# Weight slots in memory: one run of 8 KB a partition, or two runs of 4 KB, in an encoder block on eight cores

## The chip, the cores and the metric

The kernel runs on the eight cores of one Trainium2 chip. Every core runs the same program on its own 64 of the 512 tokens and reads its own copy of all the weights. Nothing passes between the cores. The time is that of the slowest core, in device microseconds (us). Five engines work side by side in a core: TensorE (PE: matrix products; its weight loads stand apart as PEld), VectorE (DVE), ScalarE (ACT), GpSimd (POOL) and SyncE (SP). Sixteen DMA engines fill the on-chip memory. SP, ACT and POOL hand them transfers, each by a queue of its own (q1 is SP's, q10 ACT's, q0 POOL's).

## The reference

All numbers are 32-bit floats; D is 2048, there is one layer, and the feed-forward width is 5632. `rope` (rotary positions), the convolution and the masks are left out here.

```python
mod = silu(c) @ w_ada + b_ada                    # 2048 x 12288: six vectors of 2048
sh1, sc1, gt1, sh2, sc2, gt2 = split(mod, 6)
h = rmsnorm(x, g_norm1) * (1 + sc1) + sh1
proj = h @ w_in                                  # 2048 x 5648: q, k, v, o, gates, attention q, k, v
m_out = sigmoid(o) * layernorm(mlstm(q, k, v) + flipped mlstm) * g      # four heads of 256
a_out = rmsnorm(windowed attention, g)                                  # eight heads of 128
x = x + gt1 * (concat(m_out, a_out) @ w_out)     # 2048 x 2048
h = rmsnorm(x, g_norm2) * (1 + sc2) + sh2
x = x + gt2 * ((silu(h @ w_gate) * (h @ w_up)) @ w_down)                # 2048 x 5632 (twice), 5632 x 2048
return rmsnorm(x, g_final)
```

## The kernel before

The host lays every weight matrix out as **slots** of 128 partitions x 2048 floats (1 MiB); a partition's 8 KB are one run in memory. On the chip a slot fills one buffer of the same shape. There are three arrays of slots:

- `w_ada`, 96 slots. POOL loads them (line 382, `ada_load`) into three buffers `araw`, one slot at a time as DVE has used up the slot before in that buffer (`ada_acc`). DVE multiplies each by entries of silu(c) and adds it up in `acc` (lines 739 and 752). The first 32 of them give the shift and scale of the first norm, and nothing can be projected before those are there.
- `w_proj`, 46 slots. SP loads them (line 360) into five buffers `raw`. The first eight hold 6 KB a partition (the k columns of three heads). PE uses them as they are (lines 1186, 1207, 1222, 1236, 1240). SP waits for `w_used`, which PE raises.
- `w_split`, 148 slots: the output projection and the feed-forward part. SP loads them in the same loop, first into the five `raw`, and into the three `araw` too as soon as POOL is done with these. For each, ACT copies the slot into `w_hi` in a rounded form (line 600), DVE takes the rest, slot minus `w_hi`, into `w_lo` (line 1008), and PE multiplies by both (line 1388). SP loads a buffer anew as soon as DVE is done with it (`lo_ok`, line 357). So up to eight slots are on their way or in work.

The order of all this is written out by hand, engine by engine. SP's queue holds the weight slots in their order of use and little else: `x` at the start, `xw` (2.5 MB) after the eighth slot, the four stores of the output at the end. ACT issues the small constants.

By time the program has three parts. Until some 150 us the first 32 slots of `w_ada` come in with `x`, `xw` and the eight short slots. From there to some 507 us PE projects and does the recurrent part and the attention, while POOL brings most of the other `w_ada` slots for use later. From then to some 1005 us the 148 `w_split` slots pass through ACT, DVE and PE.

Of the kernel before, what the change touches and what calls it, by code (L numbers as in the profile page):

```python
# [16 lines left out]
P = 128  # L17
# [15 lines left out]
CH = 512  # L33
# [9 lines left out]
SLOT = 2048  # L43


COL_Q, COL_K, COL_V, COL_O = 0, 1024, 2048, 3072
# [10 lines left out]
EARLY = EARLY_HEADS * HD  # L57
NK = 2 * QUARTERS
# [7 lines left out]
NPROJ = NK + 2 * len(GROUPS)  # L66
# [9 lines left out]
NSPLIT = len(SPLIT)  # L76
# [15 lines left out]
RAWS, ADAS, PARTS = 5, 3, 4  # L92
# [5 lines left out]
BUF = [s % RAWS for s in range(FF0)] + [FF_ORDER[(s - FF0) % len(FF_ORDER)] for s in range(FF0, NPROJ + NSPLIT)]  # L98
# [49 lines left out]
def program(nc, a):  # L148
    ctx = ExitStack()
    with ctx:  # L150
# [40 lines left out]
        wbuf = raw + araw  # L191
# [73 lines left out]
        def sem(name):  # L265
            return ctx.enter_context(nc.semaphore(name))

        misc_ps = sem("misc_ps")
        w_ld = [sem(f"w_ld{i}") for i in range(RAWS + ADAS)]
        ada_ld = [sem(f"ada_ld{i}") for i in range(ADAS)]  # L270
# [61 lines left out]
        def group_done(i):  # L332

            return w_used, NK + 2 * i + 2
# [7 lines left out]
        @block.sync  # L342
        def _(sp):
            for tb in range(TB):
                sp.dma_start(xn[:, tb, :], a["x"][tb * P:(tb + 1) * P, :]).then_inc(x_ld[tb], 16)
            for s in range(NPROJ + NSPLIT):

                if s < RAWS:
                    sp.wait_ge(ada_acc, W_AFTER[s])
                else:  # L350
                    o = BUF_BEFORE[s]
                    if o is None:
                        sp.wait_ge(ada_acc, N_ADA)
                    elif o < NPROJ:
                        sp.wait_ge(w_used, o + 1)
                    else:
                        sp.wait_ge(lo_ok, o - NPROJ + 1)
                src = a["w_proj"][s] if s < NPROJ else a["w_split"][s - NPROJ]
                n = 2 * EARLY if s < NK else SLOT
                sp.dma_start(wbuf[BUF[s]][:, 0:n], src[:, 0:n]).then_inc(w_ld[BUF[s]], 16)  # L360
                if s == NK - 1:

                    sp.dma_start(hw[:], a["xw"]).then_inc(xw_ld, 16)

            for i in range(4):
                sp.wait_ge(y0_ok if i < 2 else y1_ok, i % 2 + 1)
                sp.dma_start(a["out"][:, i * CH:(i + 1) * CH], gt1b[0:OWN, i * CH:(i + 1) * CH]).then_inc(out_st, 16)
            sp.wait_ge(out_st, 64)


        @block.gpsimd
        def _(pool):
            ch = Chain(pool, pool_chain)

            def ada_load(n):
                if n >= ADAS:
                    pool.wait_ge(ada_acc, n - ADAS + 1)
                g, k = ADA_STEPS[n - ADA1] if n >= ADA1 else (0, 0)
                dst = araw[n % ADAS]
                if k < KT:  # L380
                    row = n if n < ADA1 else ADA1 + g * KT + k
                    pool.dma_start(dst[:], a["w_ada"][row]).then_inc(ada_ld[n % ADAS], 16)  # L382
                else:
                    pool.dma_start(dst[0:1, :], a["b_gate"][g - 2:g - 1, :]).then_inc(ada_ld[n % ADAS], 16)

            for n in range(ADAS):
                ada_load(n)
            ch.link(pool.memset(ident[:], 0.0))
            pool.affine_select(out=ident[:], in_=ident[:], compare_op=ALU.not_equal, fill=1.0, base=0,
                               pattern=[[-1, P]], channel_multiplier=1).then_inc(consts_ok, 1)  # L390
            ch.link(pool.memset(fold2[:], 0.0))
            ch.link(pool.affine_select(out=fold2[:], in_=fold2[:], compare_op=ALU.not_equal, fill=1.0, base=0,
                                       pattern=[[-1, OWN]], channel_multiplier=1))
            pool.affine_select(out=fold2[:], in_=fold2[:], compare_op=ALU.not_equal, fill=1.0, base=-OWN,
                               pattern=[[-1, OWN]], channel_multiplier=1).then_inc(consts_ok, 1)

            ch.link(pool.memset(rot_m[:], 0.0))
            ch.link(pool.affine_select(out=rot_m[:], in_=rot_m[:], compare_op=ALU.not_equal, fill=-1.0, base=-AD // 2,
                                       pattern=[[-1, P]], channel_multiplier=1))
            pool.affine_select(out=rot_m[:], in_=rot_m[:], compare_op=ALU.not_equal, fill=1.0, base=AD // 2,  # L400
                               pattern=[[-1, P]], channel_multiplier=1).then_inc(consts_ok, 1)
            pool.memset(ones[:], 1.0).then_inc(consts_ok, 1)
            pool.memset(halfpi, np.pi / 2).then_inc(consts_ok, 1)
            ch.link(pool.memset(halfneg[:], -0.5))

            for tb in range(TB):
                pool.wait_ge(msx_ok, tb + 1)
                pool.tensor_tensor(rsx[:, tb:tb + 1], rsx[:, tb:tb + 1], halfneg[:, 0:1], ALU.pow).then_inc(rsx_ok, 1)
                ada_load(ADAS + tb)
            for n in range(ADAS + TB, XW_AT):  # L410
                ada_load(n)

            pool.wait_ge(xw_ld, 16)
            pool.wait_ge(rsw_ok, 1)
            for k in range(4):
                part = hw[:, 4 * k:4 * k + 4, :]
                pool.tensor_tensor(part, part, rsw[:].unsqueeze(1).broadcast_to([P, 4, WIN]), ALU.mult).then_inc(xw_ok, 1)
                ada_load(XW_AT + k)
            for n in range(XW_AT + 4, TRI_AT):
                ada_load(n)  # L420

            pool.wait_ge(*group_done(G0["k"]))
            for d in range(2):
                sign = 1 - 2 * d
                ch.link(pool.memset(tri[d][:], 1.0))
                ch.link(pool.affine_select(out=tri[d][:], in_=tri[d][:], compare_op=ALU.is_ge, fill=0.0, base=0,
                                           pattern=[[-P * sign, TB], [sign, S]], channel_multiplier=-sign))
                first = cst[:, C_TR + TB * d:C_TR + TB * (d + 1)].unsqueeze(2).broadcast_to([P, TB, S])
                pool.tensor_tensor(tri[d][:], tri[d][:], first, ALU.subtract).then_inc(tri_ok, 1)
            for n in range(TRI_AT, N_ADA):  # L430
                ada_load(n)

            def own_rms(i):
                pool.wait_ge(xms_ok, i + 1)
                pool.tensor_tensor(rs1[0:OWN, i:i + 1], rs1[0:OWN, i:i + 1], halfneg[0:OWN, 0:1], ALU.pow)\  # L435
                    .then_inc(xrs_ok, 1)

            own_rms(0)
            own_rms(1)
# [1128 lines left out]
```

## Time and profile before

| what | value |
|---|---|
| time, median of 3 runs | 1028.62 us (1021.23, 1028.62, 1052.19) |
| profiled execution, span of the slowest core (core 0) | 1029.1 us, which is its time in this metric |
| spans of the eight cores in it | 1006.8 to 1029.1 us |
| busy, share of the span | PE 76%, DVE 68%, ACT 39%, POOL 9% |
| DMA | 312.57 MB on core 0, mean 304 GB/s |
| DMA packets | 44,223 on core 0 |
| chain that ended last | PE 38%, DMA 37%, DVE 12%, ACT 6%, issue 6% |

Two views need a word. In the DMA view a packet is one run of memory that one DMA engine moves, or one short write by which an engine tells that its part of a transfer is done; a queue's share is the time that its packets took, as a share of the time of all 16 engines. In the chain of waits, a piece that is called DMA lasts from the issue of a transfer to its landing, so it holds the time that the transfer stood in the queue behind others.

### The profile page before, as it was taken

The page shows a single profiled execution, that of the slowest core. Times are in us where ns is not written, and L with a number is a line of the kernel's source. Part 1 is how long each engine was busy: PE and PEld are TensorE (multiplying, and loading weights), DVE is VectorE, ACT ScalarE, POOL GpSimd, SP SyncE. Part 2 cuts the span into 40 slices and gives each one's busy share as a digit, 9 for nine tenths or more (in the row PEclk, how much of TensorE's full clock was granted, in tenths as well). Part 3 has the DMA queues.
Part 4 walks back from the last instruction along what each step waited for, and adds up shares of the span by engine and source line. Part 5 has one row for each costly group of instructions (what it writes and reads, how often), then busy time and mean ns, then how long its engine had stood idle before and what let it go on. Part 6 is the DMA issues. An engine that isn't in the chain of part 4 may idle for free.

```text
span 1029.1 us, 9226 instructions; the slowest of 8 cores (1006.8 to 1029.1 us)
## 1 busy us (share of the span) xinstructions
PE 787.1 (76%) x2910; PEld 497.8 (48%) x2910; DVE 703.1 (68%) x625; ACT 402.6 (39%) x392; POOL 89.1 (9%) x129
## 2 busy tenths in 40 slices
PE   0547759899999999889856748979677676776675
PEld 0423324335546555468534526656455454555452
DVE  2475748664969265668468866977777777777784
ACT  2710000320100011143144556867666666666573
POOL 2101105111441000101000000000000000000000
PEclk9969779988887789899978878999999999999998
DMA  9999998999869979987989997999999999999990
GB/s 275 304 315 275 277 327 283 289 324 301 289 189 321 335 247 329 346 283 239 313 289 335 332 358 242 319 339 342 325 338 339 338 331 339 343 326 341 336 354 23
DMA packets 44223, 312.57 MB, mean 304 GB/s; under 512 B 4976, under 2 KB 5648, under 8 KB 7312
## 3 DMA queue, kind: packets, MB, share of 16 engines
q1 hardware_dynamic: 28976, 208.68, 60.6%
q0 software_dynamic: 13888, 100.69, 30.1%
q10 hardware_dynamic: 1312, 2.62, 1.0%
q8 instruction: 24, 0.39, 0.1%
q14 instruction: 23, 0.19, 0.1%
HBM read 311.45 MB, written 0.52 MB: 303 GB/s over the span
## 4 chain that ended last, share of the span: by engine, by line
PE 38%; DMA 37%; DVE 12%; ACT 6%; issue 6%; DVEq 0%; ACTq 0%; POOL 0%; SPq 0%; POOLq 0%
DMA raw<-w_split 21%; PE ps L1222 11%; DMA araw<-w_ada 9%; DVE w_lo L1008 6%; PE ps L1207 5%; PE ps L1186 4%; ACT w_hi L600 4%; DMA araw<-w_split 4%; PE ps L1388 4%; PE ps L1372 3%; DVE acc L739 2%; PE ps L1240 2%; DMA widx<-widx 1%; PE ps L1236 1%; PE ps L1320 1%
## 5 line engine op out<-in xcount | busy, mean ns | idle before, releaser
L1008 DVE TENSOR_TENSOR w_lo<-raw,w_hi 128x2048 fp32r<-128x2048 f32 x96 | 218.8, 2290 | 78.7 <-ACT w_hi L600 78.6
L1388 PE MATMUL ps<-w_hi,cat 128*128 128x512 f32 x416 | 176.3, 424 | 89.9 <-DVE w_lo L1008 82.5
L600 ACT ACTIVATE w_hi<-raw 128x2048 fp32r<-128x2048 f32 x96 | 182.8, 1912 | 116.9 <-DMA raw<-w_split 101.8
L752 DVE SCALAR_TENSOR_TENSOR acc<-araw,csil,acc 128x2048 f32<-128x2048 f32 x60 | 145.6, 2427 | 75.7 <-DMA araw<-w_ada 74.1
L1388 PE MATMUL ps<-w_lo,cat 128*128 128x512 f32 x416 | 168.6, 405 | 0.0
L1388 PEld LDWEIGHTS ps<-w_hi,cat 128*128 128x128 f32 x416 | 81.3, 196 | 137.9 <-issue 123.0
L1008 DVE TENSOR_TENSOR w_lo<-araw,w_hi 128x2048 fp32r<-128x2048 f32 x51 | 116.5, 2291 | 27.2 <-ACT w_hi L600 26.8
L739 DVE SCALAR_TENSOR_TENSOR acc<-araw,csil,acc 128x1024 f32<-128x1024 f32 x60 | 84.4, 1406 | 50.9 <-DMA araw<-w_ada 46.8
L1186 PE MATMUL ps<-hT,raw 128*128 128x512 f32 x192 | 92.0, 643 | 33.7 <-DVE hT L807 33.7
L600 ACT ACTIVATE w_hi<-araw 128x2048 fp32r<-128x2048 f32 x51 | 97.1, 1912 | 42.4 <-DMA araw<-w_split 42.3
L1222 PE MATMUL ps<-raw,hw 128*64 128x256 f32 (+1 forms) x384 | 99.7, 427 | 0.9 <-DMA raw<-w_proj 0.9
L1388 PE MATMUL ps<-w_hi,acat 128*128 128x512 f32 x172 | 73.3, 426 | 24.1 <-DVE w_lo L1008 22.9
L382 POOL DMA_DIRECT2D araw<-w_ada x96 | 51.8, 540 | 437.0 <-DVE acc L752 307.6
L1388 PEld LDWEIGHTS ps<-w_lo,cat 128*128 128x128 f32 x416 | 81.6, 196 | 15.0 <-issue 0.2
L1186 PEld LDWEIGHTS ps<-hT,raw 128*128 128x128 f32 x192 | 39.5, 208 | 83.2 <-issue 83.2
L1222 PEld LDWEIGHTS ps<-raw,hw 128*64 128x64 f32 (+1 forms) x384 | 58.9, 156 | 41.9 <-issue 12.0
L1388 PE MATMUL ps<-w_lo,acat 128*128 128x512 f32 x172 | 69.2, 402 | 0.0
L1388 PEld LDWEIGHTS ps<-w_hi,acat 128*128 128x128 f32 x172 | 33.3, 193 | 42.9 <-issue 36.8
L485 ACT ACTIVATE hw<-hw,mod 128x320 f32<-128x320 f32 x16 | 8.8, 639 | 103.0 <-DVE mod L801 103.0
L435 POOL TENSOR_TENSOR tiny<-tiny,halfneg 64x1 f32<-64x1 f32 x2 | 1.1, 554 | 454.6 <-DVE tiny L1059 454.6
L1142 PE MATMUL ps<-ident,xn 128*128 128x128 f32 x64 | 11.5, 363 | 37.5 <-ACT xn L457 33.2
L1222 PE MATMUL ps<-raw,ph 128*64 128x256 f32 x128 | 30.7, 401 | 8.6 <-ACT hm L636 8.4
(261 smaller groups left out, 780.7 us busy)
## 6 DMA issues: line engine op xcount, KB each, us to landing
raw<-w_split SPq DMA_DIRECT2D x97, 1024.0 KB, 20.1
araw<-w_ada POOLq DMA_DIRECT2D x96, 1024.0 KB, 11.3
araw<-w_split SPq DMA_DIRECT2D x51, 1024.0 KB, 20.3
raw<-w_proj SPq DMA_DIRECT2D x38, 1024.0 KB, 12.7
raw<-w_proj SPq DMA_DIRECT2D x8, 768.0 KB, 11.5
xn<-x SPq DMA_DIRECT2D x4, 1024.0 KB, 17.6
hw<-xw SPq DMA_DIRECT2D x1, 2560.0 KB, 22.1
xown<-x_own ACTq DMA_DIRECT2D x1, 512.0 KB, 11.0
```

Of the source, the lines that this page charges most:

```text
L382: pool.dma_start(dst[:], a["w_ada"][row]).then_inc(ada_ld[n % ADAS], 16)
L600: A(w_hi[z % PARTS][:], wbuf[BUF[s]][:], ACT.Copy).then_inc(hi_ok, 1)
L739: ins = V.scalar_tensor_tensor(out=dst, in0=part, scalar=c, in1=dst, op0=ALU.mult, op1=ALU.add)
L752: V.scalar_tensor_tensor(out=dst[:], in0=src[:], scalar=csil[:, k:k + 1], in1=dst[:], op0=ALU.mult, op1=ALU.add).then_inc(ada_acc, 1)
L1008: V.tensor_tensor(w_lo[z % PARTS][:], wbuf[BUF[s]][:], w_hi[z % PARTS][:].bitcast(F32), ALU.subtract)\
L1142: last = pe.transpose(b[:, k * P:(k + 1) * P], xn[:, tb, (4 * q + k) * P:(4 * q + k + 1) * P], ident[:])
L1186: last = pe.matmul(ps[f][:], w[:, k, f * P:(f + 1) * P], hT[:, kt, :], start=(kt == 0), stop=(kt == KT - 1))
L1207: last = pe.matmul(ps[2 * (i % 2) + f][:, 0:n], w[:, k, f * P:(f + 1) * P], moving(kt), start=(kt == 0), stop=(kt == KT - 1))
L1222: last = pe.matmul(ps[2 * (i % 2)][0:n, 0:256], tokens(kt), w[:, k, :], start=(kt == 0), stop=(kt == KT - 1))
L1240: last = pe.matmul(ps[2 * (i % 2) + t][:, 0:256], hw[:, kt, t * P:(t + 1) * P], w[:, k, :], start=(kt == 0), stop=(kt == KT - 1))
L1372: last = pe.matmul(b[:, 0:256], xn[:, j, kt * P:(kt + 1) * P], pT[:, j, :], start=(j == 0), stop=(j == TB - 1))
L1388: last = pe.matmul(bk[:, 0:CH], stat, w[z % PARTS][:, part], start=(first and k == 0 and w is w_hi), stop=(last_ and k == len(lhs) - 1 and ...
```

## The change

The host stores each slot of the three arrays as two halves, each 128 rows of 4 KB, one half after the other. A partition's first 4 KB lie in the first half, its second 4 KB in the second, 512 KB further on. A slot is still loaded by one DMA, into the same buffer in the same order of floats; its source is now read as 128 partitions x 2 halves x 1024 floats. The eight short slots have two runs of 3 KB a partition in place of one of 6 KB. The order of instructions on the five engines is the same, the waits too; only the shape of 290 DMAs differs.

```diff
@@ SP's loop over the slots
                 src = a["w_proj"][s] if s < NPROJ else a["w_split"][s - NPROJ]
-                n = 2 * EARLY if s < NK else SLOT
-                sp.dma_start(wbuf[BUF[s]][:, 0:n], src[:, 0:n]).then_inc(w_ld[BUF[s]], 16)
+                n = EARLY if s < NK else SLOT // 2
+                dst = wbuf[BUF[s]][:, 0:2 * n].rearrange("p (h c) -> p h c", h=2)
+                sp.dma_start(dst, src[:, :, 0:n].transpose([1, 0, 2])).then_inc(w_ld[BUF[s]], 16)
@@ ada_load, on POOL
-                    pool.dma_start(dst[:], a["w_ada"][row]).then_inc(ada_ld[n % ADAS], 16)
+                    pool.dma_start(dst[:].rearrange("p (h c) -> p h c", h=2), a["w_ada"][row].transpose([1, 0, 2]))\
+                        .then_inc(ada_ld[n % ADAS], 16)
@@ the host's layout
+    def halves(m):
+
+        return m.reshape(P, 2, SLOT // 2).transpose(1, 0, 2)
+
-    w_proj = np.zeros((NPROJ, P, SLOT), f)
+    w_proj = np.zeros((NPROJ, 2, P, SLOT // 2), f)
...
-            w_proj[NK + 2 * i + h] = part.reshape(8, P, 256).transpose(1, 0, 2).reshape(P, SLOT)
-    w_split = np.empty((NSPLIT, P, SLOT), f)
+            w_proj[NK + 2 * i + h] = halves(part.reshape(8, P, 256).transpose(1, 0, 2).reshape(P, SLOT))
+    w_split = np.empty((NSPLIT, 2, P, SLOT // 2), f)
...
+    w_ada_s = np.ascontiguousarray(w_ada_s.reshape(-1, P, 2, SLOT // 2).transpose(0, 2, 1, 3))
```

## Rows read from the trace of the kernel before

**Rows 1.** The page, its slices: DMA share in tenths, GB/s, 40 slices of 25.7 us.
```profile
DMA  9999998999869979987989997999999999999990
GB/s 275 304 315 275 277 327 283 289 324 301 289 189 321 335 247 329 346 283 239 313 289 335 332 358 242 319 339 342 325 338 339 338 331 339 343 326 341 336 354 23
DMA packets 44223, 312.57 MB, mean 304 GB/s; under 512 B 4976, under 2 KB 5648, under 8 KB 7312
```

**Rows 2.** Stretches: start:end, length, busy us by engine (instructions), clock, DMA share, GB/s.
```profile
core 0: us, PE busy (x) PEld busy (x) DVE busy (x) ACT busy (x) POOL busy (x), PEclk, DMA share, GB/s
0.00:150.00 150.00, 74.65 (x232) 40.68 (x232) 78.03 (x95) 28.78 (x35) 20.43 (x48) 0.87 0.95 294
150.00:507.00 357.00, 341.03 (x1198) 196.57 (x1199) 236.04 (x294) 59.24 (x124) 63.95 (x72) 0.87 0.89 292
507.00:1005.00 498.00, 357.78 (x1442) 254.25 (x1440) 377.94 (x220) 308.37 (x219) 4.23 (x8) 0.94 0.97 328
```

**Rows 3.** The chain of waits from 745 to 850 us: start us, length us, what.
```profile
748.82 21.00 DMA raw<-w_split
...
769.90 1.92 ACT w_hi L600
...
771.92 2.30 DVE w_lo L1008
...
774.28 20.44 DMA raw<-w_split
...
799.19 19.93 DMA raw<-w_split
...
823.59 21.19 DMA raw<-w_split
...
849.24 21.80 DMA raw<-w_split
```

**Rows 4.** The whole chain: the pieces between which the last stage turns DMA-paced.
```profile
507.43 15.53 DMA raw<-w_split
...
550.02 11.51 DMA araw<-w_ada
...
564.61 9.72 DMA araw<-b_gate
...
669.68 18.49 DMA raw<-w_split
```

**Rows 5.** DMA view, core 0, 700 to 950 us: SP's queue: packets, MB, share of 16 engines.
```profile
q1 hardware_dynamic: 11510, 83.81, 99.7%
```

**Rows 6.** DMA view, core 0, 992 to 1000 us.
```profile
q1 hardware_dynamic: 470, 3.40, 100.8%
```

**Rows 7.** Stretches of 8 us, core 0, then core 1; columns as in Rows 2.
```profile
976.00:984.00 8.00, 6.52 (x32) 4.93 (x30) 6.63 (x4) 5.26 (x6) 0.00 (x0) 1.00 0.99 341
992.00:1000.00 8.00, 6.55 (x31) 4.62 (x29) 7.30 (x5) 5.92 (x4) 0.00 (x0) 1.00 1.01 425
...
core 1: us, PE busy (x) PEld busy (x) DVE busy (x) ACT busy (x) POOL busy (x), PEclk, DMA share, GB/s
976.00:984.00 8.00, 6.00 (x34) 4.87 (x33) 7.09 (x4) 5.36 (x4) 0.00 (x0) 1.00 0.99 342
992.00:1000.00 8.00, 6.32 (x23) 3.68 (x22) 6.49 (x6) 4.11 (x5) 0.00 (x0) 1.00 0.02 7
```

**Rows 8.** DMA view, core 0, 37 to 46 us: POOL's and ACT's queues.
```profile
q0 software_dynamic: 274, 1.99, 64.6%
q10 hardware_dynamic: 145, 0.17, 7.3%
```

**Rows 9.** Waits, engine waited for: us in total, times, longest us.
```profile
SPq L357 <- DVE w_lo L1008: 401.1, 138, 14.6
...
POOL araw L382 <- DVE acc L752: 307.6, 54, 30.6
...
POOL araw L382 <- DVE acc L739: 114.9, 28, 10.8
```

**Rows 10.** DMA issues by line: duration ns min/median/max of the issue, first and last start.
```profile
L360 SPq DMA_DIRECT2D raw<-w_split x97: 327/328/386, 503.6 to 987.9; - x97
...
L382 POOL DMA_DIRECT2D araw<-w_ada x96: 527/527/703, 1.6 to 559.0; - x96
...
L384 POOL DMA_DIRECT2D araw<-b_gate x2: 499/502/505, 448.8 to 564.6; - x2
```

More of the change, by code:

```diff
@@ L1509 @@
         np.asarray(v)[0] for v in (x, c, positions, w_ada, b_ada, w_in, w_conv, w_out, w_gate, w_up, w_down))
-    w_proj = np.zeros((NPROJ, P, SLOT), f)
+    def halves(m):
+        return m.reshape(P, 2, SLOT // 2).transpose(1, 0, 2)
+    w_proj = np.zeros((NPROJ, 2, P, SLOT // 2), f)
     for s in range(NK):
-        part = w_in[2 * s * P:(2 * s + 2) * P, COL_K:COL_K + EARLY]
-        w_proj[s, :, 0:2 * EARLY] = part.reshape(2, P, EARLY).transpose(1, 0, 2).reshape(P, 2 * EARLY)
+        w_proj[s, :, :, 0:EARLY] = w_in[2 * s * P:(2 * s + 2) * P, COL_K:COL_K + EARLY].reshape(2, P, EARLY)
     for i, (_, c0) in enumerate(GROUPS):
@@ L1522 @@
             kt = (k + 8) % KT
-            w_split[z] = w_out[kt * P:(kt + 1) * P]
+            w_split[z] = halves(w_out[kt * P:(kt + 1) * P])
         elif kind == "down":
-            w_split[z] = w_down[j * CH + k * P:j * CH + (k + 1) * P]
+            w_split[z] = halves(w_down[j * CH + k * P:j * CH + (k + 1) * P])
         else:
             w = w_gate if kind == "gate" else w_up
-            w_split[z] = w[k * 512:(k + 1) * 512, j * CH:(j + 1) * CH].reshape(4, P, CH).transpose(1, 0, 2).reshape(P, SLOT)
+            part = w[k * 512:(k + 1) * 512, j * CH:(j + 1) * CH]
+            w_split[z] = halves(part.reshape(4, P, CH).transpose(1, 0, 2).reshape(P, SLOT))
     first = w_ada[:, 0:2 * D].reshape(KT // 2, 2, P, 2, QUARTERS, CH).transpose(4, 0, 2, 1, 3, 5).reshape(ADA1, P, SLOT)
     w_ada_s = np.concatenate([first] + [w_ada[:, g * D:(g + 1) * D].reshape(KT, P, D) for g in ADA])
+    w_ada_s = np.ascontiguousarray(w_ada_s.reshape(-1, P, 2, SLOT // 2).transpose(0, 2, 1, 3))
     w_gates = np.ascontiguousarray(w_in[:, COL_G:COL_G + GATES].reshape(KT, P, GATES).transpose(1, 0, 2))
```

## The prediction

> **What bounds the kernel now.** I read the DMA slices of the page first. The DMA engines are nine tenths busy or more in most of the 40 slices, and the mean is 304 GB/s for 312.57 MB [rows 1]: this kernel mostly waits for memory, and a change of the run length touches nearly every byte. Then I cut the span at the places where the chain of waits changes its kind [rows 2]. There are three stretches.
>
> From 0 to 150 us DMA is 0.95 busy at 294 GB/s and no compute engine is busy for more than 78 of the 150 us. From 150 to 507 us PE is busy for 341 of 357 us; here PE sets the pace, and DMA at 0.89 has room. From 507 to 1005 us DMA is 0.97 busy at 328 GB/s, and no engine is busy for more than 378 of 498 us.
>
> In the last stretch the chain is a loop [rows 3]: a slot is issued, lands some 21 us later, takes 1.92 us on ACT and 2.30 us on DVE, and so frees the buffer for the next issue. From 748.82 to 849.24 us four rounds pass, 25.1 us each. A round is eight slots (eight buffers), 8.39 MB, so 334 GB/s. DVE's work in a round is 8 x 2.30 = 18.4 us, so DVE would take over as the bound only if DMA were a quarter faster. The loop stands unbroken from 669.68 us; between 507 and there the chain has three long DMA pieces (15.53, 11.51 and 9.72 us) among other work [rows 4].
>
> How long is the DMA-paced time? The first stretch counts 0.95 x 150 = 142 us, the loop 1005 - 670 = 335 us, and of the 163 us between I take half, 81 us; the bounds for that part are the 37 us of the three pieces and all 163. Together 558 us (514 to 640). **One per cent of DMA rate is worth 5.6 us.** Two per cent of the time, 20.6 us, about what a measurement of this kernel can tell from no change, takes 3.7% of rate.
>
> **What sets the DMA rate.** Two rows decide the argument. Between 700 and 950 us SP's queue alone fills the engines: 83.81 MB in runs of 8 KB are 10,231 runs, and 99.7% of 16 engines x 250 us are 3,988 us, so a run takes 390 ns [rows 5]. Between 992 and 1000 us the same core moves 3.40 MB, 415 runs, in 100.8% of 16 x 8 us: 311 ns a run [rows 6]. What is different there? Core 1 has finished loading: 7 GB/s, while core 0 goes from 341 to 425 GB/s; 16 us earlier both stood at 341 and 342 [rows 7]. So two cores share a memory that gives them some 336 GB/s each, and a DMA engine by itself could do a quarter more. Out of 390 ns, 79 ns are waiting for the shared memory.
>
> **The change part by part.** It removes and moves no instruction and no wait, and the bytes are the same. It doubles the runs of 290 DMAs: 290 x 128 = 37,120 packets more on the 44,223 of [rows 1].
>
> 1. *The price of one run more.* No row shows 4 KB runs. The nearest are runs of 1 to 2 KB beside runs of 8 KB. From 37 to 46 us ACT's queue moves 0.17 MB in 145 packets in 7.3% of 16 x 9 us: 72 ns for 1,172 bytes on the mean. POOL's queue in the same stretch moves 1.99 MB, 243 runs, in 64.6%: 383 ns for 8,192 bytes [rows 8]. A straight line through both gives 0.0443 ns a byte and 20 ns a run beside the bytes; two runs of 4 KB are then 403 ns against 383. So the price lies between 0 and 20 ns for each 8 KB. With the partner loading, an engine has 79 ns of waiting in every 8 KB, four times that price. If the shared memory is the bound, the extra engine time is taken out of that waiting. I take 0. Its cover is the partner's load; without it (the last 8 us of core 0) 20 ns on 311 is 6%, half a microsecond. The Trainium skill speaks against the change here: the page "DMA: Bandwidth & Descriptors", section "Why small descriptors are slow (HBM only)", has a fixed cost of about 3 cycles a packet beside one cycle for each 32 bytes. That would be 262 cycles against 259 for 8 KB, 1.2%, and by it alone the time would be 1029 + 6.4 = 1035 us, if an engine's own time set the pace; the 390 ns beside the 311 say that it doesn't.
>
> 2. *How well the shared memory serves the shorter runs.* An engine now goes back and forth between two places 512 KB apart. No row shows this. Bounds: below, the 20 ns unhidden, 20/390 = 5.1% less rate, 28 us more. Above, the fastest slice of the page, 358 GB/s against 336 [rows 1], 6.5% more rate, 558 x (1 - 336/358) = 34 us less. The nearest row is the pair's own steady rate, with the same bytes and the same engines. I take 0.
>
> 3. *The issue.* SP's issue of a slot is 0.33 us and POOL's 0.53 us [rows 10]. POOL's issue of one row of 8 KB takes 0.50 us, so 128 runs cost it hardly more than one, and 256 should not either: 0; if it doubled, 0.53 us would stand ahead of each of the first 32 `w_ada` slots, of which three are on their way at once, some 6 us at most. SP's queue is 7 slots deep in the loop, and it waits for DVE 401 us in all [rows 9]; another 0.33 us there is covered by transfers in flight: 0. POOL too waits for DVE, 308 and 115 us.
>
> 4. *The middle stretch.* PE paces it; DMA at 0.89 can lose 5% and still end in time. 0.
>
> The sum is 0 on the profiled 1029.1 us. That execution lies 0.5 us above the median of the runs (1028.62), the lower two of which have 1024.9 as their mean. **Forecast: 1027 us**, no change.
>
> **The rivals.**
>
> *The memory serves 4 KB runs better, faster.* Place: the shared memory, in the first and last stretch. For it: an engine alone does 425 GB/s, so the memory's order of service is all that holds the pair at 336, and that is what the change touches; a slice of 358 shows that more can pass. Against it: the rate of the pair is very steady, 325 to 343 in eleven slices running, as under a ceiling [rows 1]. Price: half of the way to 358 is 347 GB/s, 17.7 us; all of the way 34 us; so 994 to 1010, say 1002 us. The Trainium skill, in "DMA: Bandwidth & Descriptors", section "iDMA fabric", has a table that bears on it: load streams of 1 MiB DMAs in 4 KiB rows on both cores of a pair reached about 702 GB/s in total, 351 each; by that figure the time would be about 1004 us. No run here shows it yet.
>
> *Each run has its price and nothing hides it, slower.* Place: the same loop. If the 79 ns are a delay that comes with the bytes whatever the engine asks for (and not a shared ceiling that gives back what the engine doesn't use), 20 ns come on top: 410 ns for 8 KB, 320 GB/s, 28 us more, 1056 us; with 12 ns it would be 1044. It decides from about 14 ns on (3.7% of 390). For it: in [rows 8], with the partner at work, the short runs got fewer bytes a nanosecond (16.2 against 21.4). Against it: those are small constants, some of them one row sent to all partitions.
>
> *The change doesn't do what it says.* If the runs are put together again on the way, the packets stay at 44,223 and the time too. The two halves lie 512 KB apart, so a read can't be one run; I give this no chance of its own.
>
> **How the numbers follow.** No change 0.46, better service 0.35, price not hidden 0.19. A part of each rival is too small to be told from no change, and a little of the forecast strays over the 2%: faster by over 2% 0.33, within 2% 0.48, slower by over 2% 0.19. Range 1000 to 1050: it leaves out the better half of the faster rival's 994 to 1010 in part, and the far end of the slower one. The forecast's own range is 1016 to 1037.
>
> **What would show it.** Packets: 81,343 on core 0, if a packet is still a run; MB the same. The rate from 700 to 950 us is the test: 336 GB/s (195 ns for 4 KB) by the forecast, 347 or more (189 ns or less) by the faster rival, 320 (205 ns) by the slower. Where the partner has stopped, 425 GB/s should fall to 16 x 8,192/331 = 396 if a run costs 20 ns, and stay if it costs nothing. The stretch that PE paces should stay 357 us long, POOL's issue near 0.53 us. The prediction is wrong if the pair's rate moves by more than 3.7%, or if a stretch other than the DMA-paced ones moves.

## The result

The changed kernel takes 1036.47 us (median of 4 runs, 1031.12 to 1040.36), the kernel before 1024.92 us beside it. The ratio is 1.0131, with a 95% interval of 1.008 to 1.0181: some 13 us slower. Ratios are of undisturbed executions alone (in a disturbed one the cores of a die show a lower clock and a longer span), which leaves out one of the kernel before, of 1052.19 us, and further on the stage times of two kernels. The time is inside the range I gave, but it is not the "no change" that I forecast: the interval leaves out 1.

The profiled execution has a span of 1032.1 us on core 3, its slowest. The slices of the page, which answer to [rows 1]:

```profile
DMA  8999899899949999969989998999999999999991
GB/s 280 279 285 311 276 323 295 273 315 311 321 159 304 342 328 334 323 237 284 323 278 336 319 313 271 344 320 343 325 340 325 336 321 342 320 338 326 332 335 47
DMA packets 81343, 312.57 MB, mean 303 GB/s; under 512 B 4976, under 2 KB 5648, under 8 KB 80528
```

The packets are the 81,343 that were forecast, the bytes are the same. The engines are as busy as before, and in the last slices they move 320 to 343 GB/s. The stretches (columns as in [rows 2]):

```profile
0.00:150.00 150.00, 77.35 (x232) 43.06 (x232) 76.02 (x91) 28.90 (x35) 26.70 (x47) 0.81 0.93 291
150.00:507.00 357.00, 317.43 (x1214) 184.61 (x1214) 238.60 (x300) 59.00 (x124) 76.17 (x74) 0.94 0.91 296
507.00:1005.00 498.00, 354.99 (x1410) 254.00 (x1410) 372.63 (x214) 304.26 (x217) 4.65 (x7) 0.93 0.99 325
```

In the last stretch DMA is busier than before, 0.99 against 0.97, and moves less, 325 against 328 GB/s. The middle stretch holds a surprise: PE is busy for 317 us, not 341, at a granted clock of 0.94 in place of 0.87 (means of the stretch). There is idle time on PE, and the chain of waits shows what filled it (start us, length us, what):

```profile
345.87 21.18 DMA raw<-w_proj
...
370.92 24.09 DMA raw<-w_proj
...
411.86 13.26 DMA araw<-w_ada
```

So the stretch that I called PE's is partly DMA's. That is not the change's doing: other cores of the same execution of the kernel before show it too. Core 3 there, the same stretch:

```profile
150.00:507.00 357.00, 320.62 (x1229) 188.11 (x1228) 237.14 (x297) 62.72 (x128) 64.33 (x73) 0.93 0.91 303
```

Of its chain from 150 to 507 us 23.1% are transfers into `araw` from `w_ada` and 4.0% transfers from `w_proj`. Core 0, on which [rows 2] were read, has the chain on PE there.

Now the test that I had named, the rate from 700 to 950 us, SP's queue, as in [rows 5]:

```profile
q1 hardware_dynamic: 21498, 82.88, 100.1%
```

82.88 MB are 20,234 runs of 4 KB in 1.001 x 16 x 250 us = 4,004 us: 198 ns a run, 396 ns for 8 KB, where [rows 5] have 390. And core 5 where its partner has stopped, 993 to 1001 us, as in [rows 6]:

```profile
q1 hardware_dynamic: 853, 3.29, 101.4%
```

803 runs in 129.8 us: 162 ns, 323 ns for 8 KB, against 311. An engine alone pays 12 ns for the second run, and beside its partner it still pays 6 of them in these two rows. (Two other such windows agree for the engine alone: 311 ns in the kernel before, and 324 in one with w_split alone in halves. Means over all cores follow for the engine beside its partner.)

The issues (duration ns min/median/max, as in [rows 10]):

```profile
L361 SPq DMA_DIRECT2D raw<-w_split x97: 367/368/2461, 499.9 to 992.0; - x97
L361 SPq DMA_DIRECT2D araw<-w_split x51: 367/1093/4458, 579.1 to 989.3; - x51
...
L383 POOL DMA_DIRECT2D araw<-w_ada x96: 713/713/855, 1.6 to 556.2; - x96
```

POOL's issue has grown from 0.53 to 0.71 us, SP's from 0.33 to 0.37, and many of SP's last much longer: SP is held in the issue.

One part of the program became shorter, and the prediction had not looked at it. POOL ends with an instruction called DRAIN; the program ends only after it. Before, then after (duration ns min/median/max, first and last start us):

```profile
L150 POOLq DRAIN  x1: 8659/8659/8659, 1020.2 to 1020.2; - x1
L150 POOLq DRAIN  x1: 3927/3927/3927, 1025.8 to 1025.8; - x1
```

Before, it outlasts everything else, by 2.5 us; after, it doesn't. From the end of the last `w_lo` to the end of the program the cores of the kernel before take 19.3 us, those of the changed kernel 16.8 (one of them 17.2). In every kernel below with halves in `w_ada`, all of it or a part, the drain lasts 3.9 us or less and the end comes these 2.5 us sooner; in every kernel without, it lasts 8.4 to 8.7 us. Why it depends on that, no run here shows.

### The profile page after: what moved, and what is told of

Same layout as the page of the kernel before. It is cut to its first block, busy times and chain, and to the rows that moved or that the text cites. A ratio compares the mean times of both kernels' runs of the same rounds, so it can differ in the third digit from the quotient of the medians.

```text
span 1032.1 us, 9226 instructions; the slowest of 8 cores (1016.2 to 1032.1 us)
## 1 busy us (share of the span) xinstructions
PE 767.2 (74%) x2910; PEld 490.6 (48%) x2910; DVE 703.2 (68%) x625; ACT 402.4 (39%) x392; POOL 108.1 (10%) x129
## 2 busy tenths in 40 slices
DMA packets 81343, 312.57 MB, mean 303 GB/s; under 512 B 4976, under 2 KB 5648, under 8 KB 80528
## 4 chain that ended last, share of the span: by engine, by line
DMA 54%; PE 16%; DVE 15%; issue 7%; ACT 5%; POOL 2%; DVEq 0%; ACTq 0%; POOLq 0%; SPq 0%
DMA araw<-w_split 24%; DMA araw<-w_ada 21%; DVE w_lo L1010 5%; PE ps L1224 5%; DMA raw<-w_proj 4%; ACT w_hi L602 4%; PE ps L1390 3%; DVE acc L754 3%; DMA raw<-w_split 3%; PE ps L1188 2%; DVE acc L741 2%; DMA araw<-b_gate 1%; PE ps L1265 1%; POOL tri L431 1%; PE ps L1398 1%
## 5 line engine op out<-in xcount | busy, mean ns | idle before, releaser
L1390 PE MATMUL ps<-w_hi,cat 128*128 128x512 f32 x416 | 179.3, 431 | 90.0 <-DVE w_lo L1010 82.3
L1390 PE MATMUL ps<-w_lo,cat 128*128 128x512 f32 x416 | 171.4, 412 | 0.0
L383 POOL DMA_DIRECT2D araw<-w_ada x96 | 69.1, 720 | 423.3 <-DVE acc L754 283.5
L1224 PE MATMUL ps<-raw,hw 128*64 128x256 f32 (+1 forms) x384 | 92.1, 401 | 9.4 <-DMA raw<-w_proj 9.1
L1390 PE MATMUL ps<-w_hi,acat 128*128 128x512 f32 x172 | 74.3, 432 | 26.3 <-DVE w_lo L1010 24.8
L1224 PEld LDWEIGHTS ps<-raw,hw 128*64 128x64 f32 (+1 forms) x384 | 55.0, 146 | 46.3 <-issue 21.0
L1390 PEld LDWEIGHTS ps<-w_lo,acat 128*128 128x128 f32 x172 | 34.1, 198 | 6.8 <-issue 0.5
## 6 DMA issues: line engine op xcount, KB each, us to landing
hw<-xw SPq DMA_DIRECT2D x1, 2560.0 KB, 20.5
```

Of the source, the lines that this page charges most:

```text
L383: pool.dma_start(dst[:].rearrange("p (h c) -> p h c", h=2), a["w_ada"][row].transpose([1, 0, 2]))\
L1224: last = pe.matmul(ps[2 * (i % 2)][0:n, 0:256], tokens(kt), w[:, k, :], start=(kt == 0), stop=(kt == KT - 1))
L1390: last = pe.matmul(bk[:, 0:CH], stat, w[z % PARTS][:, part], start=(first and k == 0 and w is w_hi), stop=(last_ and k == len(lhs) - 1 and ...
```

## The experiments

Three explanations stood at first. **Theory 1:** each run has a price on the DMA engine, and the shared memory doesn't hide it. **Theory 2:** the two places 512 KB apart make the memory slower. **Theory 3:** the loss is not in the loop of the last stretch but in POOL's longer issue and in slots that come late to PE.

The table has all runs. A kernel's time is that of its slowest core; since eight cores spread over some 20 us, I also give the mean core: the mean of the eight spans over the runs, less the same for the kernel before beside it. The last three columns are from one profile of each kernel, means over its eight cores of times in the timeline: when ACT's first w_hi starts (all ahead of the last stretch), from there to the end of the 16th w_lo, and from the 41st to the 148th w_lo (107 slots of the loop).

| kernel | ratio | 95% interval | mean core, us | first w_hi | to 16th | 107 slots |
|---|---|---|---|---|---|---|
| before | | | | 506.9 | 75.8 | 331.2 |
| before, again | 0.999 | 0.9935 to 1.0046 | +2.0 | 508.9 | 74.6 | 327.6 |
| the change (first runs) | 1.0131 | 1.008 to 1.0181 | | 511.3 | 76.1 | 335.7 |
| the change, again | 1.0141 | 1.0102 to 1.0181 | +13.8 | 515.1 | 76.2 | 336.7 |
| w_split only | 1.011 | 1.0073 to 1.0146 | +9.9 | 506.0 | 73.9 | 335.9 |
| w_ada only | 1.0127 | 1.0088 to 1.0165 | +8.7 | 515.8 | 80.1 | 327.2 |
| w_proj only | 0.9999 | 0.9972 to 1.0027 | +1.2 | 504.7 | 74.8 | 327.6 |
| w_ada and w_proj | 1.0076 | 1.0048 to 1.0105 | +9.0 | 509.3 | 79.5 | 328.1 |
| 4 KB runs side by side | 1.0205 | 1.016 to 1.0249 | +20.5 | 518.7 | 76.3 | 337.7 |
| quarters, 2 KB runs | 1.0553 | 1.0504 to 1.0601 | +52.9 | 531.3 | 77.6 | 352.5 |
| pairs, 16 KB runs | 1.0077 | 1.0047 to 1.0108 | +9.4 | 503.4 | 75.4 | 326.2 |
| POOL late, one memset | 1.0065 | 1.0002 to 1.0129 | +4.1 | | | |
| POOL late, two memsets | 1.0029 | 0.9976 to 1.0083 | +4.9 | 515.0 | 75.8 | 326.2 |
| first 32 of w_ada | 0.999 | 0.9936 to 1.0045 | +2.0 | 509.5 | 74.3 | 324.8 |
| other 64 of w_ada | 1.0082 | 1.0054 to 1.011 | +9.5 | 510.6 | 80.4 | 327.2 |
| POOL late for these 64 | 1.0029 | 1.001 to 1.0048 | +3.5 | | | |

The kernel before, run against itself, is off by 2.0 us on the mean core: what is not clear of that says nothing. The last column reads by itself: eight kernels with 8 KB runs in w_split have 324.8 to 331.2 us, 327.5 on the mean; four with 4 KB have 335.7 to 337.7, 336.5 on the mean. The loop loses 9 us. All times of kernels with halves in w_ada hold the 2.5 us gained at the end, so these kernels lose 2.5 us more on the way than the ratio and the mean core say.

### The whole change, and one array at a time

The whole change once more is the same kernel. For w_split alone, SP's loop is split by the kind of slot:

```diff
+                if s < NPROJ:
+                    n = 2 * EARLY if s < NK else SLOT
+                    sp.dma_start(wbuf[BUF[s]][:, 0:n], a["w_proj"][s][:, 0:n]).then_inc(w_ld[BUF[s]], 16)
+                else:
+                    dst = wbuf[BUF[s]][:].rearrange("p (h c) -> p h c", h=2)
+                    sp.dma_start(dst, a["w_split"][s - NPROJ].transpose([1, 0, 2])).then_inc(w_ld[BUF[s]], 16)
```

For w_ada alone only POOL's line has the change. What was expected of the whole:

> The whole change once more, as the yardstick for the parts that run beside it. All theories: ratio 1.013 (1.008 to 1.018), some 13 us. If it comes out under 1.005, the first result was partly a matter of the runs, and the parts are read against the smaller number.

Of w_split alone:

> Halves for the 148 slots of w_split alone; w_proj and w_ada as before. Theory 1 (each run has a price that the shared memory doesn't hide): the loop of the last stretch pays it, 1 to 1.6% of 335 to 500 us, so 4 to 8 us, ratio 1.004 to 1.008. Theory 2 (the memory is slower because an engine goes back and forth over 512 KB): the same here. Theory 3 (the loss is not in the loop but in what POOL issues and in late slots for PE): ratio 1.000 to 1.002.

Of w_ada alone:

> Halves for the 96 slots of w_ada alone, which POOL loads; POOL's issue becomes 0.71 us in place of 0.53. Theory 1: the first stretch pays 1 to 1.6% of 142 us, about 2 us, and the slots of w_proj that share the engines with it land a little later; ratio 1.002 to 1.004. Theory 3: most of the 13 us, ratio 1.007 to 1.012. Theory 2: as theory 1.

The whole came out at 1.0141, as before. w_split alone cost 1.1%: all of it in the loop (335.9 us for 107 slots), nothing ahead of it (506.0). That is theory 1's place, or theory 2's, with somewhat more than the 4 to 8 us expected. w_ada alone cost 1.27%, which theory 3 alone had expected. So two things are lost, and the parts, 9.9 and 8.7 us on the mean core, add up to more than the 13.8 of the whole. The 2.5 us gained at the end are in the whole and in w_ada alone, so the losses on the way are 9.9, 11.2 and 16.3 us. That needed an answer of its own (below).

### Is it the distance?

All slots in two runs of 4 KB, side by side with 256 bytes of filling between them, so that an engine walks straight on:

```diff
+        out = np.zeros((m.shape[0], P, 2, SLOT // 2 + 64), f)
+        out[:, :, :, 0:SLOT // 2] = m.reshape(-1, P, 2, SLOT // 2)
...
+                sp.dma_start(dst, src[:, :, 0:n]).then_inc(w_ld[BUF[s]], 16)
```

> All slots in two runs of 4 KB a partition, but the two lie side by side in memory, 256 bytes of filling between them, so that an engine walks on through memory as before. Theory 1 (the number of runs): as slow as the whole change, ratio 1.010 to 1.015. Theory 2 (the distance of 512 KB): ratio 1.000 to 1.004.

It is slower than the change, 1.0205, more than theory 1 had expected too, and its loop is as slow (337.7 us). So theory 2 falls: runs side by side are no faster than runs 512 KB apart. One reservation stays: here the rows start at multiples of 4,352 bytes, and if that costs something of its own in the loop, it would hide a gain by nearness. Why the kernel loses some 7 us more than the change on the mean core, most of it ahead of the loop (first w_hi at 518.7), is not known; whether it is the row starts was not tried.

### How much is a run?

Quarters: every slot as four parts of 128 rows of 2 KB, the change with 4 in place of 2. Pairs: the other way, the 132 feed-forward slots two by two, one DMA of 2 MB into neighbouring buffers, 16 KB a partition in one run.

```diff
+            for s in range(FF0, NPROJ + NSPLIT, 2):
...
+                    sp.wait_ge(lo_ok, max(o for o in before if o is not None) - NPROJ + 1)
+                sp.dma_start(pairbuf[BUF[s]][:], a["w_pair"][(s - FF0) // 2]).then_inc(w_ld[BUF[s]], 16)
```

> All slots as four parts of 128 rows of 2 KB. Three runs more for each 8 KB in place of one. Theory 1 (a price for each run): the last stretch loses three times as much rate, 700 to 950 us move 80.0 to 81.0 MB in place of 82.9 (before: 83.9 to 84.6); ratio 1.03 to 1.045; on POOL an issue takes about 1.1 us. Theory 2 (being in more than one place at a time costs, the number doesn't matter): as the whole change, 1.013 to 1.018.

> The other way: the 132 feed-forward slots are loaded two by two into neighbouring buffers, by one DMA of 2 MB with one run of 16 KB a partition; buffers come free in twos. Theory 1: half a run fewer for each 8 KB gives back half of what 4 KB cost in the last stretch: 700 to 950 us move 84.5 to 85.0 MB, 2 to 4 us gained, of which up to 2 are lost at the end, where the last pair lands at once; ratio 0.995 to 1.000. Theory 2: 8 KB runs have no price left to save, and the coarser buffers cost a little: 1.000 to 1.006.

The DMA view from 700 to 950 us, SP's queue, on one core of each (the slowest). Quarters:

```profile
q1 hardware_dynamic: 40040, 79.51, 97.9%
```

Side by side:

```profile
q1 hardware_dynamic: 21442, 82.65, 99.3%
```

w_split only:

```profile
q1 hardware_dynamic: 21431, 82.63, 99.9%
```

Before, again:

```profile
q1 hardware_dynamic: 11684, 85.08, 99.6%
```

Pairs:

```profile
q1 hardware_dynamic: 5875, 85.51, 99.7%
```

Worked out as above, 8 KB take 403 ns in four runs, 394 and 396 in two, 384 in one, 382 in half a run. (The short writes that tell of a DMA's end are in the share too; they take the same part in all.) One core is not much: over all eight cores of each kernel the means are 408 ns for quarters, 393 to 394 for the four kernels with 4 KB runs, 383 to 389 for the eight with 8 KB (385 on the mean), and 382 for pairs. In bytes that is 84.65 MB with 8 KB and 82.91 with 4 KB, 2.1% less. The price is there at every step: 6 ns for a run between a half and one, 8 to 9 between one and two, 7 between two and four. Theory 1 holds for the loop. Two things stay open. A rate 2.1% lower makes 107 slots 7 us longer, not the 9 of the table. And whether the price is the engine's own or the memory's for a shorter run, these runs don't separate; it is there for an engine alone too.

Quarters lost more than three times what the change did, 53 us against 14, and more than theory 1 had expected (1.03 to 1.045); their rate is below the 80 to 81 MB expected, and POOL's issue takes 0.75 us, not 1.1. The chain of its page has a new member, SP's own queue:

```profile
SPq 28%; DMA 27%; PE 24%; DVE 8%; issue 5%; ACT 4%; POOL 2%; DVEq 0%; ACTq 0%; POOLq 0%
```

and SP's issues show it (line, operation, count: duration ns min/median/max):

```profile
L361 SPq DMA_DIRECT2D raw<-w_split x97: 367/2795/8374, 518.3 to 1042.9; - x97
```

An issue is held 2.8 us in the median, near the 3.3 us that a slot takes at this rate, and the engines are no longer full (97.9%). With 4 KB the hold is there too, but the engines stay at 99 to 100%, so it costs nothing yet.

Pairs have the highest rate, 85.5 MB on the mean of the cores, as theory 1 says. But their 107 slots are only 1 us shorter than the mean of the 8 KB kernels, where I had expected 2 to 4, and one of these (324.8) is shorter still: what half a run saves is not clear of the spread. The ratio, 1.0077, is above what either theory had expected. They lose elsewhere: their first w_hi comes early (503.4), but from the 16th to the 41st w_lo they take 93.4 us where the kernel before takes 83.9. A likely cause is that two buffers have to be free at once where the loop begins; that was not tried apart. So 8 KB is not beaten here.

### What does w_ada lose?

Theory 3 said POOL's longer issue; theory A, formed now, says that the queues take turns by runs, so that short runs of one get a smaller part of the engines beside long runs of the other. Two kernels for A: halves for w_ada and w_proj together, and for w_proj alone (SP's line split as above, the other way).

> Halves for w_ada and for w_proj, w_split as before. Theory A (POOL's and SP's queues take turns by runs, so w_ada in short runs beside w_proj in long ones gets the smaller part of the engines): less slow than w_ada alone, ratio 1.003 to 1.007 in place of 1.013; the mean core some 4 us over that of before, which is what the whole change (13.8) leaves over w_split alone (9.9). Theory B (the runs' price and POOL's issue alone): as slow as w_ada alone or slower, 1.012 to 1.016.

> Halves for the 46 slots of w_proj alone. Theory A (turns by runs): w_ada, in runs twice as long, gets the larger part of the engines in the first stretch, where it sets the pace; ratio 0.994 to 0.999. Theory B (each run has its price): PE paces the middle stretch and covers it, ratio 1.000 to 1.003.

w_ada and w_proj together came to 1.0076, just above what theory A had expected, and on the mean core to 9.0 us, as much as w_ada alone: by times alone, A would fall. w_proj alone does nothing, 0.9999, which theory B had expected and A had not. The traces say more. From 338 to 352 us POOL loads w_ada and SP w_proj at once. Before, again (packets, MB, share):

```profile
q0 software_dynamic: 317, 2.33, 48.8%
q1 hardware_dynamic: 316, 2.31, 48.6%
```

Halves for w_ada and w_proj:

```profile
q0 software_dynamic: 601, 2.31, 50.2%
q1 hardware_dynamic: 600, 2.30, 49.5%
```

Halves for the last 64 of w_ada, w_proj in long runs (a kernel from below):

```profile
q1 hardware_dynamic: 412, 3.00, 61.7%
q0 software_dynamic: 411, 1.56, 37.5%
```

As many packets from the one queue as from the other; so with runs of unlike length POOL's queue gets 1.56 MB where SP's gets 3.00. It holds the other way round too. With w_proj alone in halves, from 340 to 348 us:

```profile
q0 software_dynamic: 229, 1.74, 60.9%
q1 hardware_dynamic: 230, 0.88, 36.8%
```

The counts are equal only while both queues have work: from 338 to 352 us this kernel has 289 packets of POOL's and 652 of SP's, as POOL's queue moves nothing before 339 us and after 349. That the queues take turns by runs is shown. What it does to the program stands in the waits from 390 to 432 us on core 0 (engine waited for: us, times, longest). Before, again:

```profile
DVE acc L752 <- DMA araw<-w_ada: 8.2, 1, 8.2
PE ps L1320 <- ACT q L560: 3.5, 1, 3.5
```

Halves for the last 64 of w_ada:

```profile
PE ps L1324 <- ACT q L564: 20.0, 1, 20.0
ACT L564 <- DVE scr L938: 16.9, 1, 16.9
DVE acc L756 <- DMA araw<-w_ada: 16.7, 3, 7.4
```

DVE has to add up its slots of w_ada before it comes to the convolution of q; the slots are late, ACT waits for DVE, PE's key scores wait for ACT. On the eight cores this wait of PE is 5.2 to 21.5 us here and 6.0 to 20.7 with all of w_ada in halves; it is 3.1 to 5.2 before, 3.1 to 4.4 with w_ada and w_proj in halves, and 3.1 to 6.8 with the whole change. So theory A is right about this wait. A part of it is made good later: with the last 64 in halves the first w_hi comes 2 to 4 us later than before, not the 5 to 9 expected. With w_ada and w_proj in halves the same thing comes back further on, where w_ada's last slots run beside w_split's long ones: from the first w_hi to the 16th w_lo that kernel takes 79.5 us, as do both others with w_ada alone short (80.1, 80.4), where before it is 75. With all three in halves it is 76. This is why the parts don't add up: w_ada alone has a loss by unlike runs that the whole has not.

### POOL's issue, and which slots

One memset (some 0.2 us) and the wait for it ahead of each of POOL's DMAs, runs of 8 KB everywhere; then two; then one, for the last 64 alone. And halves for the first 32 slots of w_ada alone, or the other 64 alone.

```diff
+                    for _ in range(1):
+                        ch.link(pool.memset(idle[:], 0.0))
                     pool.dma_start(dst[:], a["w_ada"][row]).then_inc(ada_ld[n % ADAS], 16)
```

```diff
+                    if n < ADA1:
+                        src = a["w_ada"][row].rearrange("(h q) (r c) -> (q r) h c", h=2, r=2)
+                        pool.dma_start(dst[:].rearrange("p (h c) -> p h c", h=2), src).then_inc(ada_ld[n % ADAS], 16)
```

> The kernel before, once more, so that its stages can be read from a second profile, on the chip of the runs beside it. Every theory: ratio 1.00 within its interval, 83.9 to 84.6 MB from 700 to 950 us.

> The kernel before, with one small memset on POOL (128 x 128, some 0.2 us, and the wait for it) ahead of each DMA of w_ada; runs of 8 KB everywhere. Theory I (w_ada in halves costs because POOL's issue takes 0.71 us in place of 0.53): some 9 us on the mean core as in w_ada alone, ratio 1.007 to 1.013. Theory R (it costs by the runs on the DMA engines): ratio 0.999 to 1.003.

> The same with two memsets. Theory I: twice as much, ratio 1.015 to 1.025. Theory R: 1.000 to 1.005.

> Halves for the first 32 slots of w_ada alone, those ahead of the projections; the other 64 and all else as before. If the cost of w_ada lies in the first stretch, where DMA paces: most of the 9 us, ratio 1.006 to 1.012. If it lies in the middle, where POOL loads beside SP's slots while PE paces: 1.000 to 1.004.

> Halves for the last 64 slots of w_ada alone, those that POOL loads while PE paces. If w_ada's cost lies there: ratio 1.006 to 1.012, the first w_hi 5 to 9 us later than in the kernel before. If it needs the first 32 too: 0.999 to 1.004.

> 8 KB runs everywhere, one memset of 0.2 us on POOL ahead of each of the last 64 DMAs of w_ada. Theory I (POOL's longer issue is the cost of w_ada in halves): as ada_rest, within its interval, 1.005 to 1.010. Theory R (the runs on the engines are): 0.998 to 1.003.

One memset came to 1.0065, two to 1.0029, both with intervals that reach nearly to 1 or past it. The delay was larger than meant. In the kernel with two, POOL's line view has (count | busy us, mean ns | idle before, releaser)

```profile
L385 POOL DMA_DIRECT2D araw<-w_ada x96 | 52.5, 547 | 54.2 <-POOL idle L384 54.2
L384 POOL MEMSET idle<- 128x128 f32 x192 | 41.7, 217 | 360.3 <-DVE acc L755 252.4 <-DVE acc L742 84.7 <-DVE acc L752 9.3
```

so (54.2 + 41.7) / 96 = 1.0 us ahead of each DMA, five times the 0.18 us by which the change puts it off. In the kernel late for the last 64 alone, with one memset, it is 0.78 us by the same reading:

```profile
L385 POOL DMA_DIRECT2D araw<-w_ada x96 | 52.2, 544 | 144.8 <-DVE acc L742 107.9 <-POOL idle L384 36.0 <-POOLq L1565 0.9
L384 POOL MEMSET idle<- 128x128 f32 x64 | 13.9, 218 | 278.6 <-DVE acc L755 260.8 <-DVE acc L752 10.8 <-DVE acc L742 5.0
```

One memset and two are thus nearly the same delay, and their times say nothing of growth. But if 0.18 us cost nine, a delay four or five times as long would cost several times nine; on the mean core these kernels lose 3.5 to 4.9 us. By that an estimate for the change's own 0.18 us is a microsecond, so theory I falls.

The first 32 slots in halves came to 0.999, the other 64 to 1.0082: nearly all of the net loss of w_ada lies in the middle, where it runs beside SP's slots, and the waits above make it the one of unlike runs. The 0.999 does not say that the first 32 cost nothing, as it holds the 2.5 us gained at the end. In the timelines (means over eight cores) the last of these 32 slots is added up at 175.7 us in this kernel and at 177.6 and 176.9 us in the two profiles of the change; in six kernels with 8 KB there and POOL as before it is 172.6 to 175.6, 173.8 on the mean. So the change loses some 3 us in the first stretch.

## Why the prediction was wrong

By its steps, in the order they were put:

*What bounds the kernel.* Right for the first and the last stretch: DMA sets their pace. With 2.1% less rate, 142 us of the first make 3 us, which is what it lost, and the loop lost 9. Wrong in part for the middle, which is not PE's alone: the one core that I read had PE at a clock of 0.87, and there slow PE hid the DMA. Cores 2 to 7 of the same execution had 0.92 to 0.94, and their chains go through slots of w_ada, most of them through w_proj too. The end, which was not counted, gave back 2.5 us.

*Step 1, the price of a run.* This is the step that failed. The size was bounded well: 0 to 20 ns for each 8 KB, and it is 12 alone. What was wrong is the value taken, 0, and the reason: that the 79 ns of waiting for the shared memory would take the price in. Beside a loading partner 8 KB became 2.1% longer, 8 of 385 ns; only about a third was taken in on the mean of the cores, half in the two rows. In these the waiting was 390 - 311 = 79 ns before and is 396 - 323 = 73 now. Put into the sum in place of 0, 2.1% at 5.6 us for one per cent gives 12 us, which is what the loop and the first stretch lost together (9 and 3): the count of DMA-paced time was sound, this term was not. The slower rival had this mechanism and named the point that decides: a delay that comes with the bytes whatever the engine asks for. It had 20 ns in place of 8, so 28 us in place of 13. The page "DMA: Bandwidth & Descriptors" of the Trainium skill, section "Why small descriptors are slow (HBM only)", has a fixed cost a packet, which I had set aside with the words that the engine's own time doesn't set the pace. The trace agrees with it in kind: one packet more has a price, 12 ns where the engine is alone. It doesn't agree in size: the estimate from the page's figures was 1.2% and 6.4 us, half of what was lost. That this estimate came to 1035 us and the kernel takes 1036 is luck, as it started from an execution of 1029.1 us, and the kernel before takes some 13 us less than the changed one.

*Step 2, the shared memory and the two places.* No cost of the place 512 KB further on was found, as taken (runs side by side are no faster). The faster rival fell: 332 GB/s in the loop of core 3, not 347.

*Step 3, the issues.* I took 0 for POOL because one row cost nearly what 128 did. It went from 0.53 to 0.71 us; by the estimate above that cost a microsecond. SP's issue is held, unforeseen, and costs nothing that the runs show at 4 KB, as the engines stay full.

*Step 4, the middle stretch.* Taken as 0; the first w_hi starts at 511.3 and 515.1 us in the two profiles of the change, where six kernels without halves in w_ada's last 64 and with POOL as before have 503.4 to 509.5, 506.6 on the mean. That is some 7 us, of which 3 were lost in the first stretch. How the rest parts into the price of the runs, POOL's issue and the spread between profiles is not settled.

So 13.8 us on the mean core are some 9 us of the loop, some 3 of the first stretch and some 4 of the middle, which was taken as covered, less the 2.5 us gained at the end.

## What to carry to other kernels

Waiting that an engine shows beside a busy partner is not slack: before a cost is called hidden by it, look for a second size in the trace, or run one, and see whether the waiting shrinks. Where transfers of two queues run side by side, their run lengths set how the engines are shared, so changing one array's alone can slow another stream down by more than the runs themselves cost. A stretch is called bound by PE only after a look at the clock that it had in that profile, and at the other cores. And a small total can hold a gain: read the end of the program by itself before a part is said to cost nothing.

## What the runs showed of the hardware

- An engine that loads alone takes 311 ns for a run of 8 KB and 162 for one of 4 KB: some 12 ns more for the same bytes in two runs. Beside a partner core the second run for each 8 KB costs 8 ns (385 and 394 ns on the means of all cores).
- While both have work, two queues share the engines by packets: 412 and 411 packets, 3.00 and 1.56 MB. The Trainium skill says so in "DMA: Bandwidth & Descriptors", section "Queues, rings and completion order" (each engine goes round the queues that have work, packet by packet; a packet there can hold several descriptors). The equal counts agree with that.
- A packet on POOL's queue isn't always a run: in the kernel with 2 KB runs POOL's queue has as many packets as with 4 KB, while SP's has one for each run (page of that kernel: packets, MB, share):

```profile
q1 hardware_dynamic: 103472, 208.68, 60.6%
q0 software_dynamic: 26176, 100.69, 30.2%
```

- SP's issue of a DMA lasts longer with shorter and so more runs on their way: medians of 0.33 us with 8 KB runs, 0.37 to 1.09 with 4 KB and 2.8 with 2 KB, up to 8.4, with some seven slots on their way.
- POOL's DRAIN at the end of the program lasts 8.7 us in the kernel before, 3.9 with all of w_ada in halves, 1.6 in quarters, the same on all eight cores; at 8.7 us it ends the program 2.5 us later.
